# Paged sample attention in a decoder step: 32 query columns in two column groups, pages turned in pieces, nine page slots

**Profile.** One profiled execution on the slowest core, in us unless ns is written; L12 is line 12 of the kernel. 1 busy time (PEld: TensorE's weight loads), 2 busy tenths in 40 slices (PEclk: granted clock), 3 DMA queues, 4 the chain that ended last, 5 costly groups with the idle time before them and its releaser, 6 DMA issues.

```text
span 2290.2 us, 35071 instructions
## 1 busy us (share of the span) xinstructions
PE 2067.7 (90%) x13366; PEld 1849.3 (81%) x13366; DVE 1121.2 (49%) x1731; ACT 757.2 (33%) x1331; POOL 535.7 (23%) x600
## 2 busy tenths in 40 slices
PE   7999889989699999978897799997699999999993
PEld 6888688858699999967544777775699999999993
DVE  4365455561422222221344367613567766766774
ACT  2354352320421222111133001003455555555552
POOL 0100101100132023100300133101445634653462
PEclk9999898969899999999997599998799999999997
DMA  8421100142132423240701255501879767967873
GB/s 217 114 68 47 48 1 4 50 129 65 45 90 56 125 84 97 70 123 1 286 1 58 108 198 221 192 25 52 259 219 293 227 204 237 303 207 218 249 228 124
DMA packets 323789, 305.96 MB, mean 134 GB/s; under 512 B 20557, under 2 KB 306656, under 8 KB 319552
## 3 DMA queue, kind: packets, MB, share of 16 engines
q1 hardware_dynamic: 305044, 225.73, 33.6%
q0 software_dynamic: 18640, 78.72, 9.9%
HBM read 276.42 MB, written 28.14 MB: 133 GB/s over the span
## 4 chain that ended last, share of the span: by engine, by line
PE 65%; issue 21%; DVE 6%; POOL 3%; DMA 2%; ACT 2%; POOLq 0%; ACTq 0%; DVEq 0%; SPq 0%
PE bank L562 14%; PE bank L1389 14%; PE bank L1385 7%; PE bank L1299 6%; PE bank L1384 2%; POOL actL L2658 2%; PE bank L840 1%; PE bank L1316 1%; PE bank L852 1%; POOL actH L2655 1%; PE bank L1042 1%; PE bank L1046 1%; PE bank L1044 1%; PE bank L1202 1%; PE bank L1201 1%
## 5 line engine op out<-in xcount | busy, mean ns | idle before, releaser
L562 PE MATMUL bank<-hT,w_ring 128*128 128x260 f32 x1600 | 362.1, 388 | 16.4 <-DVE hT L1454 16.0
L562 PEld LDWEIGHTS bank<-hT,w_ring 128*128 128x128 f32 x1600 | 308.4, 193 | 66.0 <-DVE hT L1454 16.8
L1389 PE MATMUL bank<-eh,ex_high 128*128 128x352 f32 x1232 | 353.8, 357 | 0.0
L1385 PE MATMUL bank<-eh,gu_pair_low 128*128 128x176 f32 x1408 | 320.4, 248 | 0.0
L1385 PEld LDWEIGHTS bank<-eh,gu_pair_low 128*128 128x128 f32 x1408 | 266.0, 192 | 0.0
L2087 DVE TENSOR_TENSOR gu_pair_low<-gu_pair,ex_high 128x1024 fp32r<-128x1024 f32 x176 | 215.0, 1226 | 48.6 <-ACT ex_high L2536 48.6
L1389 PEld LDWEIGHTS bank<-eh,ex_high 128*128 128x128 f32 x1232 | 234.1, 190 | 0.0
L2153 ACT ACTIVATE arena<-bank 128x512 f32<-128x512 f32 (+4 forms) x190 | 81.1, 450 | 370.5 <-PE bank L562 191.0
L2536 ACT ACTIVATE ex_high<-gu_pair 128x1024 fp32r<-128x1024 f32 x176 | 179.8, 1050 | 34.5 <-DMA gu_pair<-in_we_up 28.7
L1389 PE MATMUL bank<-eact,ex_high 128*128 128x352 f32 x640 | 180.3, 355 | 0.0
L1385 PE MATMUL bank<-eact,down_pair_low 128*128 128x176 f32 x704 | 162.8, 246 | 0.0
(11 more groups left out here) (480 smaller groups left out, 3641.1 us busy)
## 6 DMA issues: line engine op xcount, KB each, us to landing
down_pair<-in_we_down SPq DMA_DIRECT2D x32, 1408.0 KB, 12.8
gu_pair<-in_we_gate SPq DMA_DIRECT2D x40, 1024.0 KB, 9.4
gu_pair<-in_we_up SPq DMA_DIRECT2D x40, 1024.0 KB, 7.9
w_ring<-in_w_in_a SPq DMA_DIRECT2D x26, 512.0 KB, 3.9
w_ring<-in_w_gate SPq DMA_DIRECT2D x22, 512.0 KB, 3.9
w_ring<-in_w_up SPq DMA_DIRECT2D x22, 512.0 KB, 3.9
arena<-in_w_down SPq DMA_DIRECT2D x16, 704.0 KB, 6.2
slots<-arena POOLq DMA_DIRECT2D x4, 2560.0 KB, 19.0
```

The source lines that it names most:

```text
L562: mm = pe.matmul(out[i][:, 0:hi - lo], w_ring[:, s, kt, :], rhs[:, kt, lo:hi], start=(kt == 0), stop=(kt == KT - 1))
L1385: mm = pe.matmul(out[:, 0:SLOTS], low, x[:, 0, :], start=False, stop=False)
L1389: mm = pe.matmul(out[:, 0:2 * SLOTS], top, x.rearrange("p a b -> p (a b)"), start=False, stop=last)
```

**Timings so far.**

| what | value |
|---|---|
| median of 3 runs | 2302.52 us (2298.39 to 2306.43) |
| profiled execution, whole | 2292.14 us |
| its span, first to last instruction | 2290.2 us |
| mean granted TensorE clock | 0.933 of full |
| PE busy | 2067.7 us (90%) |
| DVE busy | 1121.2 us (49%) |
| first turn of a page group | 1298.04 us |
| first score matmul | 1301.09 us |
| first matmul of the output projection behind it | 1500.49 us |

**Computes.**

```python
s_past = (jnp.einsum('bqhc,bkc->bhqk', q_lat, ckv_past).astype(F32)
          + jnp.einsum('bqhr,bkr->bhqk', q_pe, kpe_past).astype(F32))
...
p = jax.nn.softmax(jnp.concatenate([s_past, s_new], -1) * MLA_SCALE, -1)
return (jnp.einsum('bhqk,bkc->bqhc', p[..., :P], ckv_past)
        + jnp.einsum('bhqk,bkc->bqhc', p[..., P:], ckv_new))
```

**Modification.** The scores are computed with 32 weight columns instead of 128: four quadrants by 8 (`HS`) instead of four by 32. The two groups of a chunk go to the first and the second column group of the array, which write partitions 0 to 31 and 32 to 63 of the bank, 256 columns each, and their matmuls alternate. PE therefore waits for both turned groups before the first score of a chunk, and `sc_done` is raised for both groups at the end of the chunk. The softmax steps work on 64 partitions by 256 instead of 128 by 512.

The exponentials now hold four quadrants in each block of 32 columns, so after DVE's turn (64 x 256, into `pturn`) ACT copies the pieces apart with eight instructions of 32 x 64 per chunk into `pexpT`, which POOL has zeroed once.

DVE's turn of a group is cut in three (`turn_rope`, `turn_part` 0 and 1), and for the group 2c + 2 the three pieces stand between the softmax steps.

There are nine page slots instead of eight; `Wq` moves into the ring behind the page slots. POOL writes `query_weights(n)` one place ahead of the load that it used to stand beside. SP loads the eight blocks of the output projection one by one, each as soon as the ring slot's last group is used (`groups_used` 28, 28, 29, 29, 29, 30, 30, 31).

```diff
-PSLOTS = 8
+PSLOTS = 9
+HS = 8
+QUAD = P // QB
+TWO = 2 * QB
...
-                for half in range(2):
+                if c < CHUNKS:
+                    pe.wait_ge(turned_ready, 2 * c + 2)
+                for blk in range(CB + RB):
                     if c < CHUNKS:
-                        G = 2 * c + half
-                        pe.wait_ge(turned_ready, G + 1)
-                    for blk in range(CB + RB):
-                        if c < CHUNKS:
-                            mm = pe.matmul(sc[:, half * GC:(half + 1) * GC], Wq[:, n % 2, blk * P:(blk + 1) * P], block_columns(G, blk),
-                                           start=(blk == 0), stop=(blk == CB + RB - 1))
...
+                        for half in range(2):
+                            mm = pe.matmul(sc[half * QB:(half + 1) * QB, 0:GC], Wq[:, n % 2, blk * QB:(blk + 1) * QB],
+                                           block_columns(2 * c + half, blk), start=(blk == 0), stop=(blk == CB + RB - 1))
+                            if blk == CB + RB - 1:
+                                mm.then_inc(sc_done, 1)
+                    if 1 <= c <= CHUNKS and blk == 1:
+                        largest_in_row(c - 1)
+                    if 1 <= c <= CHUNKS and blk == 4:
+                        largest_spread(c - 1)
+                    if c >= 3 and c % 2 and blk == 7:
+                        sample_sums((c - 3) // 2)
...
+            dve.tensor_reduce(lane8, ident.rearrange("p (j h) -> p h j", h=HS)[:, 0:H, :], X, ALU.add)
...
+            def turn_rope(G):
...
+                dve.transpose(turned[:, G % TSLOTS, GP * KV:GP * QHP], kpe)
+
+            def turn_part(G, part):
+
+                at = slice(part * GP * KV // 2, (part + 1) * GP * KV // 2)
+                ckv, _ = page_slot(G)
+                ins = dve.transpose(turned[:, G % TSLOTS, at], ckv[:, at])
+                if part:
+                    ins.then_inc(turned_ready, 1)
...
-                    dve.transpose(pexpT[:, v % 2, :], pexp[:, v % 2, :]).then_inc(pexpT_ready, 1)
+                    dve.transpose(pturn[0:TWO, v % 2, :], pexp[0:TWO, v % 2, 0:GC]).then_inc(probs_turned, 1)
                 if 2 * c + 3 < GROUPS:
-                    turn(2 * c + 3)
+                    turn_rope(2 * c + 3)
+                    turn_part(2 * c + 3, 0)
+                    turn_part(2 * c + 3, 1)
...
+                act.wait_ge(probs_turned, c + 1)
+                if c >= 2:
+                    filled(act, ("pv", c - 2))
+                for half in range(2):
+                    for a in range(QUAD):
+                        src = pturn[half * QB:(half + 1) * QB, c % 2, :].rearrange("k (t a h) -> k t a h", t=GP, a=QUAD)[:, :, a, :]
+                        dst = pexpT[a * QB:(a + 1) * QB, c % 2, half * GC:(half + 1) * GC].rearrange("k (t j) -> k t j", t=GP)[:, :, 0:HS]
+                        ins = act.activation(dst, src, ACT.Copy)
+                ins.then_inc(pexpT_ready, 1)
...
-            for G in range(PSLOTS, GROUPS):
+            load_group(PSLOTS - 1)
+            for G in range(PSLOTS - 1, GROUPS):
                 if G % NG == 0:
                     query_weights(G // NG)
-                pool.wait_ge(groups_used, G - PSLOTS + 1)
-                load_group(G)
+                if G >= PSLOTS:
+                    pool.wait_ge(groups_used, G - PSLOTS + 1)
+                    load_group(G)
```

More of the change, by code:

```diff
@@ L195, in build @@
         olat, otmp = bit(2, NB * H), bit(2, H)
+        lane8 = bit(H)
         lg, lgm, lgs, chosen = bit(5, NE), bit(5), bit(5), bit(5, NE)
@@ L1263, in largest_in_row @@
                 b = claim(pe, ("pmT", c))
-                pe.transpose(b[0:1, 0:P], pmax[:, c % 2:c % 2 + 1], ident).then_inc(full(("pmT", c)), 1)
+                pe.transpose(b[0:1, 0:TWO], pmax[0:TWO, c % 2:c % 2 + 1], ident[0:TWO, 0:TWO]).then_inc(full(("pmT", c)), 1)
             def largest_spread(c):
@@ L1279, in sample_sums @@
                 b = claim(pe, ("ptot", n))
-                pe.matmul(b[:, 0:H], ones, psums, start=True, stop=True).then_inc(full(("ptot", n)), 1)
+                pe.matmul(b[:, 0:H], ones[0:TWO, :], psums[0:TWO, :], start=True, stop=True).then_inc(full(("ptot", n)), 1)
                 b = claim(pe, ("pvT", n))
@@ L1918, in _ @@
             dve.wait_ge(own_prod, 3)
-            def turn(G):
+            def turn_rope(G):
                 dve.wait_ge(pages_in[G % PSLOTS], 32 * (G // PSLOTS + 1))
@@ L1924, in turn @@
                     dve.wait_ge(sc_done, G - TSLOTS + 1)
-                ckv, kpe = page_slot(G)
-                to = turned[:, G % TSLOTS, :]
-                dve.transpose(to[:, 0:GP * KV], ckv)
-                dve.transpose(to[:, GP * KV:GP * QHP], kpe).then_inc(turned_ready, 1)
+                _, kpe = page_slot(G)
+                dve.transpose(turned[:, G % TSLOTS, GP * KV:GP * QHP], kpe)
[5 more added lines that the diff above has]
+                    ins.then_inc(turned_ready, 1)
             for G in range(2):
-                turn(G)
+                turn_rope(G)
+                turn_part(G, 0)
+                turn_part(G, 1)
             for c in range(CHUNKS + 2):
@@ L1958, in _ @@
                         filled(dve, ("ptot", done - 1))
-                    dve.tensor_scalar(psums, head_of, rtot, None, ALU.mult).then_inc(psum_ready, 1)
+                    dve.tensor_scalar(psums[0:TWO], lane8[0:TWO], rtot[0:TWO], None, ALU.mult).then_inc(psum_ready, 1)
+                if 2 * c + 2 < GROUPS:
+                    turn_part(2 * c + 2, 0)
                 if 1 <= c <= CHUNKS:
@@ L1967, in _ @@
                 if 2 * c + 2 < GROUPS:
-                    turn(2 * c + 2)
+                    turn_part(2 * c + 2, 1)
                 if 1 <= c <= CHUNKS:
@@ L2701, in _ @@
             filled(pool, ("mos", 1))
-            for G in range(NG, PSLOTS):
+            for G in range(NG, PSLOTS - 1):
                 load_group(G)
+            pool.memset(pexpT, 0.0).then_inc(zeros, 1)
             freed(pool, "qlat")
             pool.memset(Wq, 0.0).then_inc(zeros, 1)
-            pool.wait_ge(zeros, 5)
+            pool.wait_ge(zeros, 6)
             freed(pool, "qrep")
@@ L2904, in _ @@
             filled(sp, ("mos", 1))
-            sp.wait_ge(groups_used, GROUPS - PSLOTS + NG)
-            weights([("o", 1, i) for i in range(KT)])
+            for i in range(KT):
+                k = ((i + 1) * KT * P - 1) // (GP * QHP)
+                sp.wait_ge(groups_used, max(G for G in range(GROUPS) if G % PSLOTS == k) + 1)
+                weights([("o", 1, i)])
             filled(sp, "ov")
```

48 lines of the change are left out of this document (24 added, 24 removed).

**Forecast.** PE, busy without a gap, was taken to bound the stage, mostly by score records. Rounds of 8.80 instead of 11.63 us gain 42.5 over 15 chunks, less 1.5, 0.2 and 1.1: 2302.52 - 39.7 = 2263 us, range 2246 to 2288.

**Effect.** The kernel now needs 1.5% less time.

The changed kernel takes **2266.9 us** (median of 4 runs, 2260.3 to 2273.2), the kernel before 2304.5 (2298.4 to 2310.6, 4 runs, three of them those of the table before): ratio on record 0.9845, interval 0.9819 to 0.9872 (the two medians alone give 0.9837). The forecast was 2263, in a range of 2246 to 2288. A second set of runs of the same kernel, against 11 of the kernel before, gave 0.9847 (0.9821 to 0.9873). The profiled execution took 2268.4 us, with a span of 2266.5.

The account below looks back on a forecast made before the run.

Parts of the forecast that it names:

- The scores: PE's score records of a chunk, two column groups side by side: 5.4 us even, 5.9 odd, mean 5.65.
- rival (b): PE scores: two adjacent column groups do not run side by side, 13.1 us per chunk, 2327 us; chance 0.04.
- rival (a): PE's breaks or ACT's copies are dearer: round between 9.6 and 10.6 us, time 2275 to 2290; chance 0.16.
- The second turn: DVE's turn of group 2c + 3, which waits for the scores of chunk c: 2.87 us in three pieces.
- the 0.5 to 1.5 named: Sign of being right: DVE waits for PE at the second turn's rotary piece by 0.5 to 1.5 us per chunk.
- The round: Scores, second turn and two handovers per chunk: 5.65 + 2.87 + 2 x 0.14 = 8.80 us, instead of 11.63.
- The copies are hidden by 0.3 us only: Eight ACT copies ahead of the value product, 1.46 us, fit beneath DVE's wait and second turn with 0.3 us cover.
- The upper bound of 2.24: ACT's eight copies at most 8 x 0.28 = 2.24 us; they would add 0.5, making the round 9.3.
- What is lost: Start 1.5 us (between 1.0 and 3.2), new reduction into `lane8` 0.2, copies in the last softmax at the end 1.1.
- The rival of a falling clock (c): Clock falls as PE waits in every chunk; at 0.5 the round is 14.4 us, time 2347; chance 0.03.
- rival d: Page loads come late and the round stays between 11.0 and 11.6 us, time 2296 to 2305; chance 0.03.
- The total: Whole kernel: 42.5 us gained less 1.5, 0.2 and 1.1 is 39.7, so 2302.52 falls to 2263 us.

Follow-up runs that it names:

- the run above: Changed kernel with each of ACT's eight copies writing the same 32 partitions that it reads; one run, 2273.0 us.
- four turned slots: Changed kernel with four slots for turned groups instead of three and eight page slots instead of nine; 2262.0 us, ratio 0.9825 to before.
- the kernel with the early signal and the filled tail: Changed kernel with four turned-group slots, ACT signalling after each half of the copies, and eight unread matmuls in the last pass's PE waits; 2243.4 us, ratio 0.9757.
- the worst schedule: Changed kernel with the three pieces of each pass's first turn put back together behind the softmax's last DVE step; 2315.1 us, with six unread matmuls per pass 2288.3.
- the filled tail: Changed kernel with 12 unread matmuls added where PE waits in the last pass; 2261.8 us, ratio 0.9823 to before.

**Why the prediction was right, and where it wasn't.**

**The scores** (5.4 even, 5.9 odd): the pairs run side by side, and rival (b) is out. The odd chunk's take 6.16 (1412.36 to 1418.52). Of these 0.17 are that a block's last record outlasts its slot (eight records take 1.03 us, four pairs 0.86). With 5.31 for the work that leaves 0.68, 0.23 for each of three breaks, where I had taken 0.20; the 0.66 of rival (a) is out. (That a change of the tiling mode drains the engine, as the Trainium skill says, "TensorEngine Tiling (Array Packing)", Key Properties, agrees with a break that costs something; no run tells the drain from the rest of the 0.23.) The rule on weight loads in the Trainium skill ("TensorE: Matmul & The Clock Gate", Part 3), by which each pair would cost 27 ns more, does not hold here: a pair more costs 0.215 us, which is the 0.216 of one record alone. (The prediction's own argument against it was weak. Eight records in 1.86 to 1.93 us, against 1.73, leave up to 25 of the 27 ns for each.)

**The second turn** (2.87): 2.89 (1408.92 to 1411.81). DVE waits there 0.52 and 1.28 us, inside the 0.5 to 1.5 named.

**The round** (8.80) is the term that was mis-sized: the 15 passes take 9.28 on the mean, 0.48 more, 7.1 us in all. Some 2 of these are two falls of the clock (a pass of 10.62 instead of 9.72, a first one of 9.98 instead of the 8.65 of kernels without that fall). For the rest two steps failed. "The copies are hidden by 0.3 us only" rested on 1.46 us for eight; they take 2.11, and the short pass is bound by them. The donor, two small activations, gave the price of copies on unchanged partitions (1.39 for eight in the run above); these change them each time. The upper bound of 2.24 was nearer. That its round of 9.3 is also the mean measured is chance: the copies add 0.3 us to seven passes, and the rest comes from elsewhere. And the sum over scores, second turn and hand-overs (9.05 in an odd chunk) left out that DVE finishes a sample between the second turn and the maxima in every second pass. In the chain, L2001 to L2011 stand there with 1.0 us; PE's own two blocks cover most of it, and PE waits 0.25 for L1953:

```profile
1413.32 0.21 PE L1272 MATMUL bank<-CF,small 64*1 64x64 f32 x1
...
1417.46 1.06 PE L1306 MATMUL bank<-arena,w_ring 128*32 128x256 f32 x8
1421.73 1.06 PE L1306 MATMUL bank<-arena,w_ring 128*32 128x256 f32 x8 [0.26 <-DVE arena L1940]
1423.04 0.21 PE L1272 MATMUL bank<-CF,small 64*1 64x64 f32 x1 [0.25 <-DVE small L1953]
```

The scores with their breaks are 5.20 us behind L1272 and 1.06 ahead of the next, 6.26 in all and 0.35 over the 5.91 of the sum; the second turn and the two hand-overs are 0.06 over theirs. With the 0.25 that makes the 0.67 between 9.05 and 9.72. That split is read from the trace; no run takes the closing block away alone. With the copies shortened, by half of them or by their partitions, the floor of the short pass was 8.65, where the forecast's terms gave 8.55.

**What is lost**: the start 1.2 (1.5 forecast, which had up to 2.2 for a second slow stretch; that stretch came, and is the long first pass counted above). The tail 4.9, where I had 1.1: the copies are there, but the fall of the clock was not in that term. The rival of a falling clock (c) was set for every pass, where it did not come true (0.98 over the stage); it came in the tail. One order of pieces away it comes in every pass and eats the whole gain.

**The pages** (rival d): DVE waits for no page load, not even with eight slots.

**The total** is nearer than its terms, and that is luck. The stage gives 29.3 us, not 39.7. Taken from the first turn on, the traces give 992.1 and 992.6 us for the kernel before, 964.1 and 962.8 for the changed one. Subtracted from the spans of all runs, that leaves what goes before the first turn: a median of 1307.6 us over the 35 runs of before beside the experiments (1299 to 1314), 1300.8 over nine of the changed kernel (1294 to 1307). About 7 us are won where the change moves no work that I could name. Between the two traces of before, the longer start goes with more time at half clock ahead of 1240 us (157 and 188 us, summed over the clock's record, each fall that begins by then counted whole). Put in order by that sum, traces of either kernel begin alike: at 157 us the first turn comes at 1298.0 (before) and 1298.2 (eight slots), at 188 us at 1309.5 (before) and 1309.7 (four turned slots). So what differs is how often those falls come, and no work. The ninth page slot isn't the cause, since the kernel with eight starts as early (median 1300.0). In the 50 runs of the other variants the median is 1302.2; in those of the kernel with the early signal and the filled tail it is 1306.4, beside 1307.0 for before in the same set of runs. Why the earlier stages run more often at the full clock, and whether the change has a part in it, stays open; without it the time would have been some 2274, still in the range.

**What to carry to other kernels.**

When a change makes a full engine wait, write down the whole ring of the next pass, with each consumer's small blocks between the large ones, and price an operation by a row with the same change of partitions from one instruction to the next, not only of the same size. Ask of each new wait on PE whether the clock will stand it: filling the waits of the tail gave 4.1 us back, and those of the worst schedule 27. Signal halves where the consumer can start on one: it hid 1 us of copies at no cost on any engine, where moving them to another engine only made that one the bound.

**What the runs showed of the hardware.**

- ACT's 32 x 64 copies space by 0.265 us where each writes other partitions than the one ahead of it, and by 0.15 where four in a row read and write the same 32, at nearly the same duration each (0.254 and 0.238): what is lost is their overlap. Copies that stay in their own partitions lose it too where the next one works on others.
- Score records of two column groups run side by side, and a pair more costs 0.215 us, no more than one record alone: the weight loads of 32 columns add nothing.
- PE's waits of 1.5 us per pass on the mean (23.1 us over 15 passes, the longest 1.8) left the granted clock at 1.00 nearly throughout; with waits of 3 us on the mean (44.6 us over 15 passes, the longest 3.7) it went to 0.50 in nearly every pass, and filled with idle matmuls it stayed at 1.00. It does not fall each time: behind the same wait of 3.20 us at the start it fell in both traces of the changed kernel, and not in those of eight slots and of the filled tail.
